# Retention's products with the sample states: one run of 64 products, or two of 32 with projection steps between

## The edit

`ret_inter` is called twice in the unit, each time for four of the eight sequences: after the third step of the first half (`at` 2), and after the second step of the second half (KT + 1, with KT = 8). Seven steps of projection products stand between the two parts. The signal to VectorE comes at the end of the second part. The products are the same, in the same order.

```diff
-            def project(u, between=None, at=KT - 1):
+            def project(u, between=None, at=KT - 1, then=None, then_at=KT):
...
                         mm = products(u, half, k)
                         if half * KT + k == at and between is not None:
                             between()
+                        if half * KT + k == then_at and then is not None:
+                            then()
                 mm.then_inc(proj, 1)
...
-            def ret_inter():
+            def ret_inter(part):
 
                 pe.wait_ge(*of(r0_in, 16))
-                for n in range(NB):
+                for n in range(STRIPS * part, STRIPS * (part + 1)):
...
-                mm.then_inc(rs_I, 1)
+                if part:
+                    mm.then_inc(rs_I, 1)
...
                     if u == S_RST:
-                        project(u, ret_inter)
+                        project(u, lambda: ret_inter(0), 2, lambda: ret_inter(1), KT + 1)
```

## The computation

```python
def step(s, inp):                       # retention, one chunk; 8 heads of 64
    qc, kc, vc = inp
    scores = jnp.einsum('bthd,bshd->bhts', qc, kc) * dmask[None]
    y = jnp.einsum('bhts,bshe->bthe', scores, vc)
    y = y + jnp.einsum('bthd,bhde->bthe', qc, s) * inner_decay[None, :, :, None]   # <- with s = state_ret
    ...
...
x = x + jnp.einsum('ble,ed->bld', mix, w_out)     # proj before it: h @ w_in, 1024 -> 5648 columns
```

## Baseline

| | |
|---|---|
| median of 3 runs | 954.91 us (954.11 to 955.33) |
| profiled execution: its time, its span | 958.53 us, 956.7 us |
| TensorE busy | 945.1 us, 99% of the span |
| VectorE, ScalarE busy | 71%, 44% |
| chain that ended last | 90% TensorE, of it 76% in lines 554 to 556 |
| granted TensorE clock, mean of the span | 0.992 |
| granted clock from 0 to 176.5, 200 to 646 and 662 to 956 us | 1.00, 1.00, 1.00 |
| granted clock from 176.5 to 200 and 646 to 662 us | 0.85, 0.79 |
| small products of line 784 | 180.03 to 184.45 us and 647.94 to 652.62 us |
| records of line 784 from 180.00 to 182.00 us (clock 1.00) | 69 with the projection's last |
| start of a projection product to start of the small product behind it | 0.22 us (200.91 to 201.13 us, line 802) |
| longest waits of TensorE | 1.7 us at the start, none other over 0.9 us |

### One profiled run, no edit

One profiled execution on the slowest core, in us unless ns is written; L12 is line 12 of the kernel. 1 busy time (PEld: TensorE's weight loads), 2 busy tenths in 40 slices (PEclk: granted clock), 3 DMA queues, 4 the chain that ended last, 5 costly groups with the idle time before them and its releaser, 6 DMA issues.

```text
span 956.7 us, 18777 instructions
## 1 busy us (share of the span) xinstructions
PE 945.1 (99%) x7942; PEld 898.9 (94%) x7942; DVE 679.9 (71%) x927; ACT 423.7 (44%) x710; POOL 43.5 (5%) x148
## 2 busy tenths in 40 slices
PE   8999999999999999999999999999999999999996
PEld 7899999999989889999999999999989988999996
DVE  6787778666995568664557877777679747786544
ACT  6432553235774145532334225532267632554243
POOL 0000101010010000000000001101101000000000
PEclk9999999899999999999999999998999999999999
DMA  7334222134234463323432442122433452562222
GB/s 277 105 116 140 69 66 67 51 111 155 91 106 158 152 223 127 131 91 111 132 128 66 135 143 67 46 67 53 159 105 101 138 200 66 221 209 67 76 80 100
DMA packets 38421, 112.56 MB, mean 118 GB/s; under 512 B 11104, under 2 KB 14048, under 8 KB 36928
## 3 DMA queue, kind: packets, MB, share of 16 engines
q1 hardware_dynamic: 38080, 110.46, 35.2%
q0 software_dynamic: 256, 0.88, 0.3%
HBM read 93.85 MB, written 17.47 MB: 116 GB/s over the span
## 4 chain that ended last, share of the span: by engine, by line
PE 90%; DVE 4%; ACT 4%; DMA 1%; issue 1%; SPq 0%; DVEq 0%; ACTq 0%
PE acc L554 26%; PE acc L556 25%; PE acc L555 25%; PE misc L690 1%; ACT decay L1033 1%; PE misc L676 1%; PE misc L743 1%; ACT w_hi L942 1%; PE misc L784 1%; PE misc L765 1%; DVE w_lo L1227 1%; PE acc L833 1%; PE misc L814 1%; ACT decay L1040 1%; PE misc L707 1%; DVE conv_out L1588 1%
## 5 line engine op out<-in xcount | busy, mean ns | idle before, releaser
L554 PE MATMUL acc<-hin,w_hi 128*128 128x288 f32 x1504 | 452.9, 301 | 0.3 <-DVE x L1673 0.3
L556 PE MATMUL acc<-hin,w_lo 128*128 128x288 f32 x1504 | 444.9, 296 | 0.0
L555 PE MATMUL acc<-hin,w_hi 128*128 128x288 f32 x1504 | 444.8, 296 | 0.0
L554 PEld LDWEIGHTS acc<-hin,w_hi 128*128 128x128 f32 x1504 | 284.2, 189 | 12.9 <-issue 11.3
L942 ACT ACTIVATE w_hi<-w_raw 128x1024 fp32r<-128x1024 f32 x119 | 125.8, 1057 | 379.9 <-PE acc L556 378.2
L555 PEld LDWEIGHTS acc<-hin,w_hi 128*128 128x128 f32 x1504 | 284.4, 189 | 0.4
L556 PEld LDWEIGHTS acc<-hin,w_lo 128*128 128x128 f32 x1504 | 284.1, 189 | 0.0
L1227 DVE TENSOR_TENSOR w_lo<-w_raw,w_hi 128x1024 fp32r<-128x1024 f32 x119 | 145.4, 1222 | 135.2 <-ACT w_hi L942 134.9
L554 PE MATMUL acc<-mix,w_hi 128*128 128x288 f32 x416 | 124.3, 299 | 1.3 <-DVE mix L1233 0.9
L556 PE MATMUL acc<-mix,w_lo 128*128 128x288 f32 x416 | 122.6, 295 | 0.0
L555 PE MATMUL acc<-mix,w_hi 128*128 128x288 f32 x416 | 122.5, 294 | 0.0
(11 more groups left out here) (218 smaller groups left out, 1052.6 us busy)
## 6 DMA issues: line engine op xcount, KB each, us to landing
w_raw<-in_w SPq DMA_DIRECT2D x119, 512.0 KB, 3.7
decay<-cum_rows SPq DMA_DIRECT2D x8, 1024.0 KB, 6.2
h<-in_ssm SPq DMA_DIRECT2D x16, 512.0 KB, 6.7
out_ssm_s<-h SPq DMA_DIRECT2D x16, 512.0 KB, 6.0
x<-in_x SPq DMA_DIRECT2D x8, 576.0 KB, 6.3
x_kept<-x SPq DMA_DIRECT2D x4, 576.0 KB, 2.8
x<-x_kept SPq DMA_DIRECT2D x4, 576.0 KB, 5.8
out_y<-x SPq DMA_DIRECT2D x8, 288.0 KB, 2.3
```

The lines of the kernel that those rows point to most:

```text
L554: pe.matmul(out, wh, hi, start=k == 0, stop=False)
L555: pe.matmul(out, wh, lo, start=False, stop=False)
L556: return pe.matmul(out, wl, hi, start=False, stop=k == KT - 1)
```

## On the chip

About level: a run takes 0.31% less time than it did.

| | before | after |
|---|---|---|
| median of 13 runs | 955.33 us | 953.03 us |
| lowest to highest | 953.82 to 958.44 us | 952.86 to 953.93 us |
| profiled execution: time, span | 958.53, 956.7 us | 952.93, 951.1 us |
| mean granted clock of the span | 0.992 | 0.997 |

The ratio over the runs is 0.9969, with a 95% interval of 0.9958 to 0.9981: faster by about 3.0 us (0.0031 x 955.33; by the interval 1.8 to 4.0 us). The two medians alone lie 2.3 us apart; the means of the 13 runs, 955.88 and 953.15 us, lie 2.7 us apart. The 3.0 us are half of the 5.9 us that were forecast. Two things stand beside it in the table. The executions of the kernel before lie 4.6 us apart and those of the kernel after 1.1 us. And the profiled execution of before is slower than every one of its other runs.

A forecast was written before the change was run, and what follows sets the result against it. TensorE was taken to bound the kernel, busy 99% of the span. Falls costing 6.3 us removed, less 0.4 us of extra changes, summed to -5.9 us, for a forecast of 949.1 us, range 947.6 to 951.8.

The forecast's parts named there:

- The mechanism: TensorE, once a layer: two runs of about 1.85 us with 2.8 us of full products between should not lower the clock.
- nothing would be given back: VectorE gets its signal at nearly the same moment; the next consumer has some microseconds of slack; states were loaded long before.
- the falls: Lowered TensorE clock in both layers: 1.6 us lost inside the small-product runs, 4.7 us behind them, together 6.3 us.
- the extra changes between projection and small products: One more change each way per layer on TensorE, about 0.2 us each layer, 0.4 us added in all.
- the reading that a run of over 4 us is not borne: From the clock on TensorE: small-product runs under 2 us seem to leave it up, one over 4 us does not.
- The rival that was named: Clock falls all the same, half-clock stretch 3 us longer per layer: about 958 us; slower by over 0.2% had chance 0.04.
- the 952 us of one remaining fall: Side case: the clock still falls in one layer only, giving about 952 us; no separate chance given.

## Afterwards

### Why the prediction was wrong

**The mechanism was right.** The prediction said that a run of 64 small products brings TensorE's clock down, that two runs of 32 with seven steps between them would not, and that nothing would be given back. The profile after shows a granted clock of 1.00 (2.4 GHz) from the first product of that unit to the products in the next unit that wait for the result, in both layers. The profile before shows 0.50 (1.2 GHz) behind the products for some 5 us. One execution of the kernel after was profiled; the others show no sign of a fall, since all 13 lie within 1.1 us of each other, less than the 1.5 us that a short fall cost, at a mean granted clock of 0.997 to 0.999.

With the products put back into one run at the earlier place, the kernel took 955.6 us and the clock fell in both layers of its profile. With the two parts only one step apart it took 956.2 us and still had a fall. The kernel before, run beside them, took 956.0 us.

On the two levels of the clock the Trainium skill, TensorE: Matmul & The Clock Gate, Part 1: The HAM clock gate, states that the gate's ratio, measured across three kernels, was only ever half or full. The trace agrees: the windows that lie inside a fall read 0.50, those outside 1.00, and values between appear only where a window holds the edge of a fall.

**The terms of the sum were nearly right, for one execution.** Forecast for the falls were 6.3 us; measured are 3.02 us per layer, the stretch of 16.76 us with a long fall less the 13.74 us of a layer of the same kernel in which none came, so 6.04 us. Forecast for the extra changes between projection and small products were 0.2 us per layer; measured are 14.03 - 13.74 = 0.29 us, so 0.58 us in all. The sum of the two is -5.46 us, against -5.9 us forecast and -5.6 us between the two profiled executions. (Taken off 954.91 us, the -5.9 us give 949.0 us; 949.1 us was written.)

**What failed is the step from the profile to the median.** The prediction took its sum off the median of 954.91 us as if every execution of the kernel before had the two falls of the profiled one. It has not. In 41 executions of the unchanged kernel the time ran from 953.60 to 958.83 us and went with the mean granted clock (correlation -0.91; 0.995 to 0.997 under 955 us, 0.990 to 0.993 over 957 us). A second profile of it, of 954.59 us, had one fall of half the length in layer 0 and none in layer 1, so the reading that a run of over 4 us is not borne failed too: the same 64 products, 3.84 us at full clock, passed there without a fall. The profiled execution of before took 958.53 us, 3.6 us above the median from which the sum was taken: it was one of the worst.

The times of the kernel before already said so, with the profiled execution's 958.53 us beside runs of 954.11 to 955.33 us. Taken off the time of the execution that the rows came from, the forecast sum gives 958.53 - 5.9 = 952.6 us, and 952.93 us was measured in the profiled execution after. The median itself was low as well: it stood on three runs, and the 41 executions have a median of 956.00 and a mean of 956.04 us, 1.1 us above it. So of the 4.0 us by which the forecast sum missed (949.0 against 953.03 us), 1.1 us is a low base and 2.9 us a gain that was put too high.

**The main cause of the measured outcome**, then, is that the change takes away clock falls which cost some 3.5 us in an average execution and not 6.0 us, and pays 0.58 us for it. Two estimates give that cost.

- From the times: free of falls the kernel before would take about 952.45 us, which is 953.03 us after, less the 0.58 us of the extra changes. The mean of its 41 executions is 3.6 us above that. This estimate is worked out from the measured gain and can't confirm it.
- From the clock: the mean granted clock was 0.99376 over the 41 executions and 0.99785 over the 13 after. The difference of 0.0041 is 3.9 us of full clock in 955 us. A long fall, 6.84 us at half clock, takes 3.42 us of full clock and cost 3.02 us, so 3.9 us should cost about 3.4 us. Less the 0.58 us that leaves 2.9 us, and the ratio of 0.9969 says 3.0 us. The estimate assumes that the low clock behind the last product is on average the same in both kernels.

No profiled execution had neither falls nor extra changes. The times of single executions also differ a little ahead of the falls: the unit began at 176.67 us in the first profile of the kernel before and at 177.29 us in the second, at a clock of 1.00 up to there.

**The rival that was named** (the clock falls all the same, 958 us) did not come. Nor did the 952 us of one remaining fall, though the time lies close to it: the profile after has no fall left, and the time is higher than forecast because the falls cost less on average and the base was low.

Why an execution gets a long fall, a short one or none is argued here and not shown. The program is the same, and the fall began 3.05 and 2.78 us after the start of the products in the first profile and 4.03 us after it in layer 0 of the second. That fits a moment of judgement that has nothing to do with the kernel's own time, so that one run of small products lies well or badly to it by chance.

The Trainium skill, in the same section of TensorE: Matmul & The Clock Gate, states that the gate's observation is free-running and does not begin with the kernel, so that the moment of a change of clock varies from run to run. What the runs here show is the varying moment and the spread of the times; what the gate looks at they do not show.

### What to carry to other kernels

When a profile shows the granted clock falling, compare the profiled execution's own time with the other runs before any sum is taken off a median: here the loss differed from one execution to the next, and a profile shows one of them. A run of tiny matmuls in a kernel that otherwise keeps TensorE full can be cut by full products, at 0.29 us here for one more cut. The full products between have to last: here 0.59 us between the two parts did not help and 2.96 us left no fall, and nothing between these was tried. Besides the median, such a change buys steadiness, here a spread of 1.1 us in place of 4.6 us.

### What the runs showed of the hardware

- In two profiled executions the same program had one short fall in one layer, and a long fall in each of two. The short fall lasted 3.4 us and the first of the long ones 6.8 us. These lengths are worked out from windows that hold an edge. In the second profile of the kernel before, 184 to 185 us reads 0.84, so the fall began at 184.68 us, and 188 to 189 us reads 0.96, so it ended at 188.08 us. In the first profile, 182 to 184 us reads 0.77 and 188 to 190 us reads 0.52, which gives 183.08 and 189.92 us. The windows of the first profile, then of the second:

```profile
182.00:184.00 2.00, 2.00 (x61) 0.77 0.18 37
...
188.00:190.00 2.00, 2.00 (x10) 0.52 0.00 0
```

```profile
184.00:185.00 1.00, 1.00 (x23) 0.84 0.00 0
185.00:186.00 1.00, 1.00 (x6) 0.50 0.06 16
...
188.00:189.00 1.00, 1.00 (x9) 0.96 0.00 0
```

- The clock can fall when the small products are already over: in layer 0 of the second profile it fell at 184.68 us, 0.2 us after the first full product behind them had started (184.48 us).
- At half clock the full products started every 0.24 us, in each of the four profiles with a fall, and at full clock every 0.13 us, so half the clock made them take 1.8 times as long and not twice.
